# Phase copies and the convolution's way out of PSUM move from VectorE to ScalarE, and VectorE takes two more taps

## The chip, the cores and the metric

The program runs on the 8 cores of one Trainium2 chip. Each core works for itself on 128 tokens of the prompt (with the tokens ahead of them that it needs) and on one sample token; the cores exchange nothing. The metric is the time on the device in microseconds (us) of the slowest core.

## The reference

One step of a decoder with two layers; each is a mixer followed by a gated feed-forward part with a causal convolution of width 3. The first mixer is a Conformer convolution module, the second a sliding-window attention. Only the first concerns us:

```python
def _conv_module(h, hist, w_pw1, b_pw1, w_dw, b_dw, ln_g, ln_b, w_pw2, b_pw2):
    a = h @ w_pw1 + b_pw1
    glu = a[..., :D_MODEL] * jax.nn.sigmoid(a[..., D_MODEL:])
    ...
    full = jnp.concatenate([hist, glu], axis=1)
    c = jax.nn.silu(_layernorm(_causal_dwconv(full, w_dw, b_dw), ln_g, ln_b))
    return c @ w_pw2 + b_pw2, full[:, -(CONV_WIDTH - 1):]
```

D_MODEL is 1024 and CONV_WIDTH is 31, so the convolution adds 31 shifted copies of each channel, each with its own factor (a tap). All is float32.

## The kernel before

Channels lie on the 128 partitions, tokens along the free axis: 294 columns at the start (NX), 264 after the convolution (N0). The 1024 channels of the convolution module are eight tiles (KT), handled one after the other; a round is the work of one tile. Every engine has its program written out in order, with semaphores between the engines; there is no planner.

Weights come as float32 (RAW). ScalarE rounds a part to the high half HI (`split_hi`, L543), VectorE subtracts to get the low half LO (`split_lo`, L767); TensorE multiplies the high half with two parts of the activations (L1342, L1343) and the low half with one (L1350).

In round m TensorE makes the two products of tile m, a value and a gate, each 16 + 8 matmuls, and then the convolution of tile m-1 (`conv`, L1415). VectorE scales the two products (VA at L896, GA at L898), ScalarE takes the sigmoid of the gate (SG, L605), VectorE multiplies them and masks the history (GLU, L901 and L903).

The convolution is shared. VectorE does the first taps by itself: `taps_of`, L839 and L841, one operation on 128x260 for each tap, added up in ACC; eight in tiles 0 to 6 and four in tile 7 (DVE_STEPS counts pairs). TensorE does the rest with diagonal matrices of taps (TAPS, loaded by SyncE, two groups of 64 channels for each tile, three buffers). For it the columns of GLU are split into even and odd ones, the two phases, which lie on two halves of the partitions in XP, so that one matmul does two taps for both phases. Each group's phases are two copies: VectorE makes those of group 0 (`phases`, L827), ScalarE those of group 1 (`phases`, L589). Each matmul of these float32 operands stands as two records in the profile. The output lies in bank 6 of PSUM, phases on the partition halves, groups side by side, and is used again by the next tile: `conv(m)` waits for s_conv of tile m-1.

VectorE's `take_conv` (L847, L854) comes two rounds after the products of its tile: a small operation for the last columns, then four on 64x130 (two groups, two phases) that each add PSUM, bias and ACC into every other column of CONV. Then it adds up CONV and its square for the layer norm (L876, L883; the square is ScalarE's, L548). The first tile's mean is taken early (`first_mean`, L1423) and subtracted from all, which TensorE does ahead of the convolution of tile 1. After the last tile `add_sums` (L1429 to L1433) makes the means, and the layer norm, the second pointwise product and the rest of the network follow.

ScalarE's order in a round is: the split of the weights of round m+2, the sigmoid of tile m, the phases of tile m, the square of tile m-2.

Of the kernel before, what the change touches and what calls it, by code (L numbers as in the profile page):

```python
# [25 lines left out]
ALU = mybir.AluOpType  # L26
ACT = mybir.ActivationFunctionType
# [3 lines left out]
P = 128  # L31
D = 1024
KT = D // P
# [5 lines left out]
HIST = CW - 1  # L39
# [21 lines left out]
LAST = HALO + TOKENS  # L61
# [28 lines left out]
HALF = P // 2  # L90
PHASES = 2
STEPS = (CW + 1) // PHASES
DVE_STEPS = [4] * (KT - 1) + [2]
PE_STEPS = [range(n, STEPS) for n in DVE_STEPS]
TAPW = max(len(r) for r in PE_STEPS) * P
ROWS_IN, ROWS_OUT = LAST // PHASES, (LAST - HIST) // PHASES
# [6 lines left out]
PBDW = PTAP + KT * CW  # L103
# [48 lines left out]
def build(nc, a):  # L152
    ctx = ExitStack()
    with ctx:
        def sb(name, shape, dt=F32, stack=ctx):
            return stack.enter_context(nc.sbuf_tensor(name, shape, dt))

        def sem(name):
            return ctx.enter_context(nc.semaphore(name))
# [10 lines left out]
        PAR = sb("PAR", [P, NPAR])  # L170
# [10 lines left out]
        with ExitStack() as s:  # L181
            GLU = sb("GLU", [P, KT, NX], F32, s)
            CONV = sb("CONV", [P, KT, N0], F32, s)
# [6 lines left out]
            XP = sb("XP", [P, 2, 2, ROWS_IN], F32, s)  # L190
            TAIL = sb("TAIL", [P, KT, NX - LAST], F32, s)
            ACC = sb("ACC", [P, LAST - HIST], F32, s)
# [57 lines left out]
        PS = ctx.enter_context(nc.psum_tensor("PS", [P, 8, 512], F32))  # L250
# [3 lines left out]
        def par(i):  # L254
            return PAR[:, i:i + 1]
# [57 lines left out]
        def shifted(m):  # L313

            return (s_d, 1) if m == 0 else (s_conv, m + 1)
# [62 lines left out]
        s_glu = sem("glu_ready")  # L378
        s_hs = sem("sample_history_convolved")
        s_own = sem("dve_setup_step")  # L380
        s_xp = [sem("phases_of_first_group_ready"), sem("phases_of_second_group_ready")]
        s_taps = [sem(f"tap_matrices_loaded{i}") for i in range(SETS)]
        s_cpe = sem("conv_of_a_group_done")
        s_lop = sem("weight_lo_ready_from_pool")
        s_acc = sem("conv_dve_tap_added")
        s_conv = sem("conv_taken")
# [144 lines left out]
        def _(act):  # L531
            F_ = nc.scalar.activation

            def split_hi(u, part=None):
                if u >= NU:
                    return
                act.wait_ge(*raw_loaded(u))
                old = [x for x in range(u % PARTS, u, PARTS) if NPIECES[x]]
                if old:
                    gate_only = NPIECES[old[-1]] == 1  # L540
                    act.wait_ge(s_mm, TILE0[old[-1]] + (1 if gate_only else UNITS[old[-1]][3]))
                for lo, hi in pieces(u) if part is None else pieces(u)[part:part + 1]:
                    F_(HI[:, u % PARTS, lo:hi], raw_unit(u)[:, lo:hi], ACT.Copy).then_inc(s_hi, 1)  # L543

            def square(n, src):
                if n >= KT + SQS:
                    act.wait_ge(*square_used(n - SQS))
                F_(square_at(n, src.shape[-1]), src, ACT.Square).then_inc(s_sq, 1)  # L548
# [3 lines left out]
            def table(f):  # L552

                F_(UNREAD[:, len(loaded) % 2:len(loaded) % 2 + 1], EPSC, f)
                loaded.append(f)
# [28 lines left out]
            def phases(m):  # L584
                act.wait_ge(s_glu, m + 1)
                if m >= 2:
                    act.wait_ge(s_cpe, 2 * (m - 2) + 2)
                for b in range(PHASES):
                    last = F_(XP[b * HALF:(b + 1) * HALF, m % 2, 1, :], GLU[HALF:P, m, b:LAST:2], ACT.Copy)  # L589
                last.then_inc(s_xp[1], 1)  # L590

            def shifted_square(m):
                act.wait_ge(*shifted(m))
                square(KT + m, CONV[:, m, :])
# [4 lines left out]
            for m in range(KT):  # L599
                if m >= 1:  # L600
                    split_hi(U_PW1 + m + AHEAD)
                act.wait_ge(s_ev, 2 * m + 2)
                if m >= 2:
                    act.wait_ge(s_glu, m - 1)
                F_(SG[:, m % 2, :], GA[:, m % 2, :], ACT.Sigmoid, bias=par(PB1 + KT + m)).then_inc(s_sig, 1)  # L605
                phases(m)
                if m >= 2:
                    shifted_square(m - 2)
            shifted_square(KT - 2)
            table(ACT.Sqrt)  # L610
            shifted_square(KT - 1)

            act.wait_ge(s_var, 1)
# [144 lines left out]
        def _(dve):  # L758
            v = nc.vector
# [56 lines left out]
            bias = PAR[:, PBDW:PBDW + KT]  # L816
# [2 lines left out]
            dve.wait_ge(s_hs, 1)  # L819
            dve.wait_ge(s_mask, 16 * 2)  # L820

            def phases(m):

                if m >= 2:
                    dve.wait_ge(s_cpe, 2 * (m - 2) + 1)
                for b in range(PHASES):
                    last = v.tensor_copy(XP[b * HALF:(b + 1) * HALF, m % 2, 0, :], GLU[0:HALF, m, b:LAST:2])  # L827
                last.then_inc(s_xp[0], 1)

            taps_done = [0]  # L830

            def taps_of(m):

                for k in range(PHASES * DVE_STEPS[m]):
                    src, tap = GLU[:, m, k:k + LAST - HIST], par(PTAP + m * CW + k)
# [9 lines left out]
            def take_conv(m):  # L845

                v.scalar_tensor_tensor(CONV[:, m, LAST - HIST:N0], GLU[:, m, LAST:NX], par(PTAP + m * CW + HIST),  # L847
                                       TAIL[:, m, :], ALU.mult, ALU.add)
                dve.wait_ge(s_cpe, 2 * m + 2)
                dve.wait_ge(s_acc, taps_done[0])  # L850
                for g in range(2):
                    rows = slice(g * HALF, (g + 1) * HALF)
                    for b in range(PHASES):
                        last = v.scalar_tensor_tensor(CONV[rows, m, b:LAST - HIST:2],  # L854
                                                      PS[b * HALF:(b + 1) * HALF, 6, g * ROWS_OUT:(g + 1) * ROWS_OUT],
                                                      PAR[rows, PBDW + m:PBDW + m + 1], ACC[rows, b:LAST - HIST:2], ALU.add, ALU.add)
                last.then_inc(s_conv, 1)

            def first_mean_taken():

# [24 lines left out]
            for m in range(KT):  # L885
                if m >= 2:
                    take_conv(m - 2)
                if m >= 3:
                    add_conv(m - 2)
                if m >= 4:  # L890
                    add_square_of(m - 3)
                dve.wait_ge(s_mm, 2 * m + 1)
                if m >= 2:
                    dve.wait_ge(s_glu, m - 1)
                    dve.wait_ge(s_sig, m - 1)
                v.tensor_tensor(VA[:, m % 2, :], bank(2 * m, NX), RS[:, 0, :], ALU.mult).then_inc(s_ev, 1)  # L896
                dve.wait_ge(s_mm, 2 * m + 2)
                v.tensor_tensor(GA[:, m % 2, :], bank(2 * m + 1, NX), RS[:, 0, :], ALU.mult).then_inc(s_ev, 1)  # L898
                dve.wait_ge(s_ev, 2 * m + 2)
                dve.wait_ge(s_sig, m + 1)  # L900
                v.scalar_tensor_tensor(GLU[:, m, :], VA[:, m % 2, :], par(PB1 + m), SG[:, m % 2, :], ALU.add, ALU.mult).then_inc(s_glu0, 1)  # L901
                dve.wait_ge(s_glu0, m + 1)
                v.tensor_tensor(GLU[:, m, 0:HALO], GLU[:, m, 0:HALO], MASK[:, 0:HALO], ALU.mult).then_inc(s_glu, 1)  # L903
                dve.wait_ge(s_glu, m + 1)
                phases(m)
                if m == 2:
                    first_mean_taken()
                if m >= 1:
                    taps_of(m - 1)
                if m < KT - 1:  # L910
                    split_lo(U_PW1 + m + AHEAD, 0)
                    split_lo(U_PW1 + m + AHEAD, 1)
            take_conv(KT - 2)
            add_conv(KT - 2)
            add_square_of(KT - 3)
# [38 lines left out]
            for i in range(KT // 2):  # L954
                last = i == KT // 2 - 1
# [179 lines left out]
            for i in range(NGROUPS + 3):  # L1135
                m = Q_FIRST + i
# [185 lines left out]
        def _(pe):  # L1322
# [82 lines left out]

            def conv(m):
                if m >= 1:
                    pe.wait_ge(s_conv, m)
                for g in range(2):
                    n = 2 * m + g  # L1410
                    pe.wait_ge(s_xp[g], m + 1)
                    pe.wait_ge(s_taps[n % SETS], 16 * (n // SETS + 1))
                    out = PS[:, 6, g * ROWS_OUT:(g + 1) * ROWS_OUT]
                    for i, j in enumerate(PE_STEPS[m]):
                        last = mm(out, TAPS[:, n % SETS, i * P:(i + 1) * P], XP[:, m % 2, g, j:j + ROWS_OUT],  # L1415
                                  start=i == 0, stop=j == STEPS - 1)
                    last.then_inc(s_cpe, 1)
# [201 lines left out]
            for i in range(NGROUPS + 2):  # L1619
                m = Q_FIRST + i  # L1620
# [130 lines left out]
def tap_matrices(w):  # L1751

    taps = np.zeros((CW + 2, D), np.float32)
    taps[1:CW + 1] = w
    for m, n in enumerate(DVE_STEPS):
        taps[0:PHASES * n + 1, m * P:(m + 1) * P] = 0
# [101 lines left out]
```

## Time and profile before

| | |
|---|---|
| median of the runs | 550.91 us |
| the profiled execution | 549.86 us |
| its span on the slowest core (core 0) | 548.0 us |
| spans of cores 1 to 7 | 546.3, 546.0, 546.9, 545.2, 544.5, 547.3, 547.1 us |
| busy: TensorE, VectorE, ScalarE, GpSimd | 514.8, 397.9, 299.8, 175.0 us |
| mean granted TensorE clock, core 0 | 0.972 of full |

The span runs from the first to the last instruction of a core. Busy times are sums over the span; a stage can have another limit than the whole. The convolution module takes the first quarter.

### The profile page before, as it was taken

The numbers are of one execution on the slowest core, as the hardware profiler recorded it, in microseconds if no ns is written. First come the engines' busy times: TensorE is split into PE (matmuls) and PEld (weight loads), VectorE is DVE, ScalarE is ACT, GpSimd is POOL, SyncE is SP. The second block draws the span as 40 slices with busy tenths as digits, with TensorE's granted clock in tenths as the row PEclk, the third lists the DMA queues.
The fourth block names the chain that finished last, engine by engine and source line by source line (L and its number), as shares of the span: only waits on it lengthen the run. The fifth ranks groups of instructions, "written<-read, shape, count | busy, mean of one in ns | idle before, by whom it ended". The sixth has DMA issues, their size and how long they took to land.

```text
span 548.0 us, 11448 instructions; the slowest of 8 cores (544.5 to 548.0 us)
## 1 busy us (share of the span) xinstructions
PE 514.8 (94%) x4274; PEld 481.4 (88%) x4274; DVE 397.9 (73%) x810; ACT 299.8 (55%) x615; POOL 175.0 (32%) x257
## 2 busy tenths in 40 slices
PE   6998999975899999999999999999999999999984
PEld 4897999974898999999999999999889999998883
DVE  4769898868888777677676475536865888888653
ACT  5642222313456876766776353340586777777662
POOL 4000000007122564444444010131231344454694
PEclk8798999989699999999999999999999999999998
DMA  7994777660266655554576263176701999999931
GB/s 201 272 339 136 219 230 255 213 221 0 78 168 159 219 207 192 173 211 155 209 282 221 106 251 115 50 202 246 165 29 51 317 325 335 331 324 322 336 134 39
DMA packets 20464, 110.14 MB, mean 201 GB/s; under 512 B 4434, under 2 KB 6994, under 8 KB 10042
## 3 DMA queue, kind: packets, MB, share of 16 engines
q1 hardware_dynamic: 20410, 109.42, 61.4%
q8 instruction: 34, 0.56, 0.4%
q14 instruction: 20, 0.16, 0.1%
HBM read 107.96 MB, written 1.46 MB: 200 GB/s over the span
## 4 chain that ended last, share of the span: by engine, by line
PE 62%; DVE 19%; DMA 5%; issue 5%; ACT 3%; POOL 3%; SPq 3%; DVEq 0%; ACTq 0%; POOLq 0%
PE PS L1342 13%; PE PS L1343 13%; PE PS L1350 12%; PE PS L1381 6%; DVE ACC L841 4%; PE PS L1361 3%; DVE LO L767 3%; DMA RAW<-in_w_pw 3%; PE PS L1415 3%; PE PS L1528 2%; POOL LO L1221 2%; PE PS L1366 2%; DMA RAW<-in_w_dn 2%; PE PS L1614 2%; DVE CONV L854 2%
## 5 line engine op out<-in xcount | busy, mean ns | idle before, releaser
L767 DVE TENSOR_TENSOR LO<-RAW,HI 128x1024 bf16<-128x1024 f32 (+1 forms) x111 | 146.6, 1335 | 20.3 <-ACT HI L543 19.9
L543 ACT ACTIVATE HI<-RAW 128x1024 fp32r<-128x1024 f32 (+1 forms) x117 | 129.6, 1129 | 17.1 <-PE PS L1350 11.9
L1342 PE MATMUL PS<-HP,HI 128*128 128x262 f32 (+2 forms) x504 | 135.1, 300 | 0.0
L1343 PE MATMUL PS<-HP,HI 128*128 128x262 f32 (+2 forms) x504 | 129.0, 288 | 0.0
L1342 PEld LDWEIGHTS PS<-HP,HI 128*128 128x128 f32 x504 | 95.5, 190 | 1.1
L1343 PEld LDWEIGHTS PS<-HP,HI 128*128 128x128 f32 x504 | 95.2, 189 | 0.1
L1350 PE MATMUL PS<-HB,LO 128*128 128x262 bf16 (+2 forms) x504 | 68.9, 279 | 0.0
L1255 POOL TENSOR_TENSOR SL<-SL,RS 128x262 f32<-128x262 f32 (+1 forms) x44 | 42.0, 954 | 48.7 <-ACT SL L654 48.7
L1350 PEld LDWEIGHTS PS<-HB,LO 128*128 128x128 bf16 x504 | 44.3, 98 | 10.4
L1266 POOL TENSOR_TENSOR T<-T 128x262 f32<-128x262 f32 (+1 forms) x44 | 41.3, 939 | 34.1 <-ACT T L647 34.1
L1415 PE MATMUL PS<-XP,TAPS 128*128 128x130 f32 x392 | 48.4, 286 | 3.0 <-DVE CONV L854 3.0
L1415 PEld LDWEIGHTS PS<-XP,TAPS 128*128 128x128 f32 x392 | 47.8, 202 | 3.5 <-DVE CONV L854 3.2
L1342 PE MATMUL PS<-MIDH,HI 128*128 128x262 f32 x176 | 44.0, 288 | 0.0
L1343 PE MATMUL PS<-MIDL,HI 128*128 128x262 f32 x176 | 43.4, 285 | 0.0
L1236 POOL TENSOR_TENSOR CONV<-CONV,MU 128x264 f32<-128x264 f32 x4 | 3.5, 900 | 112.5 <-DVE MU L923 112.5
L990 DVE SCALAR_TENSOR_TENSOR T<-G,PAR,T 128x262 f32<-128x262 f32 (+1 forms) x44 | 18.7, 424 | 22.5 <-POOL T L1266 22.5
L1381 PE MATMUL PS<-HF,RAW 128*128 128x132 f32 x272 | 34.3, 278 | 0.0
L630 ACT ACTIVATE HP<-X,PAR 128x264 fp32r<-128x264 f32 (+1 forms) x16 | 8.2, 515 | 47.4 <-DVE X L792 35.2
L1342 PEld LDWEIGHTS PS<-MIDH,HI 128*128 128x128 f32 x176 | 33.3, 189 | 0.1
L1343 PEld LDWEIGHTS PS<-MIDL,HI 128*128 128x128 f32 x176 | 33.3, 189 | 0.0
L1381 PEld LDWEIGHTS PS<-HF,RAW 128*128 128x128 f32 x272 | 31.9, 189 | 0.0
L646 ACT ACTIVATE T<-G,PAR 128x262 f32<-128x262 f32 (+1 forms) x44 | 19.9, 452 | 20.4 <-DVE G L984 20.3
(199 smaller groups left out, 999.2 us busy)
## 6 DMA issues: line engine op xcount, KB each, us to landing
RAW<-in_w_in SPq DMA_DIRECT2D x39, 1024.0 KB, 6.5
RAW<-in_w_dn SPq DMA_DIRECT2D x15, 1408.0 KB, 8.5
RAW<-in_w_pw SPq DMA_DIRECT2D x11, 1024.0 KB, 9.1
TAPS<-in_w_taps SPq DMA_DIRECT2D x14, 768.0 KB, 6.5
XRAW<-in_w_in SPq DMA_DIRECT2D x5, 1024.0 KB, 6.8
RAW<-in_w_q SPq DMA_DIRECT2D x4, 1024.0 KB, 6.7
RAW<-in_w_o SPq DMA_DIRECT2D x3, 1024.0 KB, 5.3
RAW<-in_w_kv SPq DMA_DIRECT2D x2, 1024.0 KB, 5.4
```

Of the source, the lines that this page charges most:

```text
L543: F_(HI[:, u % PARTS, lo:hi], raw_unit(u)[:, lo:hi], ACT.Copy).then_inc(s_hi, 1)
L646: F_(T2[:, f % 2, :], G[:, f % 2, 1:n + 1], ACT.Copy, scale=ffn_par(l, f, 1))
L767: v.tensor_tensor(LO[:, u % PARTS, lo:hi], raw_unit(u)[:, lo:hi], HI[:, u % PARTS, lo:hi].bitcast(F32), ALU.subtract).then_inc(s_lo, 1)
L841: v.scalar_tensor_tensor(ACC[:, :], src, tap, ACC[:, :] if k else M0[:, 0:LAST - HIST], ALU.mult, ALU.add).then_inc(s_acc, 1)
L990: v.scalar_tensor_tensor(T1[:, f % 2, :], G[:, f % 2, SPARE:n], ffn_par(l, f, 2), T1[:, f % 2, :], ALU.mult, ALU.add).then_inc(s_c3, 1)
L1255: g.tensor_tensor(SL[:, f % 2, :], SL[:, f % 2, :], RS[:, 1, SPARE:n], ALU.mult).then_inc(s_sr, 1)
L1266: g.tensor_tensor(T1[:, f % 2, :], T1[:, f % 2, :], T2[:, f % 2, :], ALU.add).then_inc(s_c2, 1)
L1342: mm(out, HI[:, u % PARTS, w], hi[:, k, c:], start=k == 0, stop=False)
L1343: mm(out, HI[:, u % PARTS, w], lo[:, k, c:], start=False, stop=False)
L1350: last = mm(out, LO[:, u % PARTS, w], bf[:, k, c:], start=False, stop=k == kt - 1)
L1381: last = mm(bank(TILE0[u] + i, rhs.shape[2] - c), raw_unit(u)[:, w], rhs[:, k, c:], start=k == 0, stop=k == kt - 1)
L1415: last = mm(out, TAPS[:, n % SETS, i * P:(i + 1) * P], XP[:, m % 2, g, j:j + ROWS_OUT], start=i == 0, stop=j == STEPS - 1)
```

## The change

ScalarE makes the phase copies of both groups. It also takes the convolution out of PSUM: four operations (two groups, two phases) that add the bias, placed after the phases of the next tile. VectorE then adds ACC in one operation on all 260 columns; it no longer makes phases and does ten taps in tiles 0 to 6. TensorE therefore does 22 matmuls for such a tile instead of 24, and its next convolution waits for ScalarE's two semaphores (even and odd columns) instead of VectorE's. The last tile is shared: ScalarE takes the even columns, VectorE the odd ones with the old operation, and then VectorE adds ACC to the even ones. The tap matrices of a group are 704 KB instead of 768 KB in tiles 0 to 6.

```diff
-DVE_STEPS = [4] * (KT - 1) + [2]
+DVE_STEPS = [5] * (KT - 1) + [2]
...
@@ ScalarE
-                for b in range(PHASES):
-                    last = F_(XP[b * HALF:(b + 1) * HALF, m % 2, 1, :], GLU[HALF:P, m, b:LAST:2], ACT.Copy)
-                last.then_inc(s_xp[1], 1)
+                for g in range(2):
+                    for b in range(PHASES):
+                        last = F_(XP[b * HALF:(b + 1) * HALF, m % 2, g, :], GLU[g * HALF:(g + 1) * HALF, m, b:LAST:2], ACT.Copy)
+                    last.then_inc(s_xp, 1)
+
+            def conv_columns(m, b):
+
+                act.wait_ge(s_cpe, 2 * m + 2)
+                for g in range(2):
+                    own = slice(g * HALF, (g + 1) * HALF)
+                    last = F_(CONV[own, m, b:LAST - HIST:2], PS[b * HALF:(b + 1) * HALF, 6, g * ROWS_OUT:(g + 1) * ROWS_OUT], ACT.Identity,
+                              bias=PAR[own, PBDW + m:PBDW + m + 1])
+                last.then_inc((s_even, s_rest)[b], 1)
...
                 phases(m)
+                if m >= 1:
+                    conv_columns(m - 1, 0)
+                    conv_columns(m - 1, 1)
                 if m >= 2:
                     shifted_square(m - 2)
             shifted_square(KT - 2)
             table(ACT.Sqrt)
+            conv_columns(KT - 1, 0)
             shifted_square(KT - 1)
@@ VectorE
-            def phases(m):
-
-                if m >= 2:
-                    dve.wait_ge(s_cpe, 2 * (m - 2) + 1)
-                for b in range(PHASES):
-                    last = v.tensor_copy(XP[b * HALF:(b + 1) * HALF, m % 2, 0, :], GLU[0:HALF, m, b:LAST:2])
-                last.then_inc(s_xp[0], 1)
...
-                dve.wait_ge(s_cpe, 2 * m + 2)
                 dve.wait_ge(s_acc, taps_done[0])
-                for g in range(2):
-                    rows = slice(g * HALF, (g + 1) * HALF)
-                    for b in range(PHASES):
-                        last = v.scalar_tensor_tensor(CONV[rows, m, b:LAST - HIST:2],
-                                                      PS[b * HALF:(b + 1) * HALF, 6, g * ROWS_OUT:(g + 1) * ROWS_OUT],
-                                                      PAR[rows, PBDW + m:PBDW + m + 1], ACC[rows, b:LAST - HIST:2], ALU.add, ALU.add)
-                last.then_inc(s_conv, 1)
+                if m == KT - 1:
+                    dve.wait_ge(s_cpe, 2 * m + 2)
+                    for g in range(2):
+                        rows = slice(g * HALF, (g + 1) * HALF)
+                        v.scalar_tensor_tensor(CONV[rows, m, 1:LAST - HIST:2], PS[HALF:P, 6, g * ROWS_OUT:(g + 1) * ROWS_OUT],
+                                               PAR[rows, PBDW + m:PBDW + m + 1], ACC[rows, 1:LAST - HIST:2], ALU.add, ALU.add)
+                    even = CONV[:, m, 0:LAST - HIST:2]
+                    dve.wait_ge(s_even, m + 1)
+                    v.tensor_tensor(even, even, ACC[:, 0::2], ALU.add).then_inc(s_conv, 1)
+                else:
+                    dve.wait_ge(s_even, m + 1)
+                    dve.wait_ge(s_rest, m + 1)
+                    v.tensor_tensor(CONV[:, m, 0:LAST - HIST], CONV[:, m, 0:LAST - HIST], ACC[:, :], ALU.add).then_inc(s_conv, 1)
...
-                dve.wait_ge(s_glu, m + 1)
-                phases(m)
@@ TensorE
                 if m >= 1:
-                    pe.wait_ge(s_conv, m)
+                    pe.wait_ge(s_even, m)
+                    pe.wait_ge(s_rest, m)
                 for g in range(2):
                     n = 2 * m + g
-                    pe.wait_ge(s_xp[g], m + 1)
+                    pe.wait_ge(s_xp, n + 1)
```

## Rows read from the trace of the kernel before

**Rows 1.** Stretches of core 0: busy us (x instructions), clock, DMA share, GB/s.

```profile
18.00:30.00 12.00, 12.00 (x82) 10.53 (x81) 7.79 (x14) 7.10 (x10) 0.00 (x0) 0.95 0.97 286
46.70:50.00 3.30, 3.30 (x17) 3.30 (x17) 2.83 (x9) 1.50 (x5) 0.00 (x0) 0.50 0.00 0
90.16:101.89 11.73, 11.73 (x98) 11.17 (x97) 10.58 (x24) 3.59 (x6) 0.00 (x0) 1.00 0.72 229
```

**Rows 2.** Timeline of TensorE, core 0: start, us, line, operation.

```profile
94.69 5.52 PE L1415 MATMUL PS<-XP,TAPS 128*128 128x130 f32 x48
99.97 0.38 PE L1342 MATMUL PS<-HP,HI 128*128 128x294 f32 x1
```

**Rows 3.** Timeline of TensorE, core 0, last two convolutions and the mean.

```profile
106.41 5.52 PE L1415 MATMUL PS<-XP,TAPS 128*128 128x130 f32 x48
114.95 8.11 PE L1415 MATMUL PS<-XP,TAPS 128*128 128x130 f32 x56 [3.02 <-DVE CONV L854]
...
124.62 0.71 PE L1433 MATMUL PS<-CONV,CONST 128*128 128x264 f32 x2 [0.66 <-DVE CONV L854]
```

**Rows 4.** Timeline of VectorE, core 0, in the rounds.

```profile
59.68 0.47 DVE L898 TENSOR_TENSOR GA<-PS,RS 128x294 f32<-128x294 f32 x1 [1.37 <-PE PS L1350]
...
85.23 0.47 DVE L827 COPY XP<-GLU 64x145 f32<-64x145 f32 x2
...
86.26 3.64 DVE L841 SCALAR_TENSOR_TENSOR ACC<-GLU,PAR,ACC 128x260 f32<-128x260 f32 x7
...
92.22 1.45 DVE L854 SCALAR_TENSOR_TENSOR CONV<-PS,PAR,ACC 64x130 f32<-64x130 f32 x4
...
96.95 0.48 DVE L827 COPY XP<-GLU 64x145 f32<-64x145 f32 x2
```

**Rows 5.** Timeline of ScalarE, core 0, in the rounds.

```profile
85.23 0.68 ACT L589 ACTIVATE XP<-GLU 64x145 f32<-64x145 f32 x2 [1.02 <-DVE GLU L903]
...
86.26 1.99 ACT L543 ACTIVATE HI<-RAW 128x1024 fp32r<-128x1024 f32 x2
95.39 0.54 ACT L605 ACTIVATE SG<-GA,PAR 128x294 f32<-128x294 f32 x1 [7.14 <-DVE GA L898]
```

**Rows 6.** Timeline of VectorE, core 0, last two takings.

```profile
113.44 1.45 DVE L854 SCALAR_TENSOR_TENSOR CONV<-PS,PAR,ACC 64x130 f32<-64x130 f32 x4
...
123.11 1.46 DVE L854 SCALAR_TENSOR_TENSOR CONV<-PS,PAR,ACC 64x130 f32<-64x130 f32 x4 [4.87 <-PE PS L1415]
```

**Rows 7.** Timeline of TensorE, core 0, first mean.

```profile
45.55 0.68 PE L1423 MATMUL PS<-CONV,CONST 128*128 128x264 f32 x2 [2.63 <-DVE CONV L854]
```

**Rows 8.** Timeline of TensorE on core 4, last line on core 1.

```profile
45.58 0.68 PE L1423 MATMUL PS<-CONV,CONST 128*128 128x264 f32 x2 [0.95 <-DVE CONV L854]
...
113.45 6.52 PE L1415 MATMUL PS<-XP,TAPS 128*128 128x130 f32 x56 [3.15 <-DVE CONV L854]
...
121.52 0.71 PE L1433 MATMUL PS<-CONV,CONST 128*128 128x264 f32 x2 [0.66 <-DVE CONV L854]
...
112.48 9.38 PE L1415 MATMUL PS<-XP,TAPS 128*128 128x130 f32 x56 [3.12 <-DVE CONV L854]
```

**Rows 9.** Groups by form, core 0: busy us, mean ns, idle before.

```profile
L647 ACT ACTIVATE T<-G,PAR 128x132 f32<-128x132 f32 x22 | 10.6, 483 | 0.0
...
L690 ACT ACTIVATE VNA<-PS 128x128 f32<-128x128 f32 x10 | 2.6, 261 | 18.0 <-PE PS L1575 17.7
...
L1006 DVE TENSOR_TENSOR MIDP<-MF,MIDP 128x132 fp32r<-128x132 f32 x22 | 6.4, 290 | 0.4 <-ACT MIDP L658 0.4
...
L876 DVE TENSOR_TENSOR SUMC<-SUMC,CONV 128x264 f32<-128x264 f32 x5 | 2.2, 433 | 0.2
```

**Rows 10.** Chain of waits, core 0: start, us, what.

```profile
17.85 15.76 DMA RAW<-in_w_pw
```

**Rows 11.** Timeline of ScalarE, core 0, a table load.

```profile
127.76 1.28 ACT L624 ACT_TABLE_LOAD   x1
130.73 0.61 ACT L624 ACTIVATE CH<-CONV,PAR 128x264 fp32r<-128x264 f32 x1 [1.69 <-DVE CONV L933]
```

More of the change, by code:

```diff
@@ L380, in build @@
         s_own = sem("dve_setup_step")
-        s_xp = [sem("phases_of_first_group_ready"), sem("phases_of_second_group_ready")]
+        s_xp = sem("phases_ready")
+        s_even = sem("even_conv_columns_taken")
+        s_rest = sem("conv_columns_taken_by_act")
         s_taps = [sem(f"tap_matrices_loaded{i}") for i in range(SETS)]
```

## The prediction

> **What bounds the kernel now.** I read the granted clock and span of each core first: the eight spans lie within 544.5 and 548.0 us, and all cores run the same program, so core 0, the slowest, is read and the others serve as repeats. The chain of waits then tells where the convolution stage stands, and a table of stretches shows that in a round of the stage (one of eight channel tiles) TensorE is busy for the whole 11.73 us at full clock while VectorE is busy 10.58 and ScalarE 3.59 [rows 1]. The timeline of each engine gives the pace. On TensorE one convolution begins at 94.69 and the next at 106.41, 11.72 later; the first has 48 recorded matmuls (24 of the program) and the products of the next tile begin at 99.97, so 0.110 each [rows 2, 3]. VectorE's phase copies come back after the same 11.72, 85.23 to 96.95, and the one wait of VectorE for TensorE in the middle of the stage is 1.37 us at 59.68 [rows 4]. So both engines close their loop at 11.72; TensorE has no gap, VectorE has only a wait of some 0.7 for the sigmoid. ScalarE idles 7.14 us before each sigmoid [rows 5].
>
> Two places lie outside this balance. Before the last convolution (tile 7) TensorE stands still for 3.02 us until VectorE has taken tile 6 out of PSUM, and the 56 matmuls that follow take 8.11 [rows 3]; the taking runs 113.44 to 114.89 [rows 6]. After it, 1.56 us pass from the end of that convolution to the mean matmul at 124.62, most of it VectorE's four operations at 123.11 [rows 3, 6]. And the first mean waits 2.63 us for tile 0 on core 0, after which the clock was 0.50 of full, the 1.2 GHz level, from 46.7 to 50.0 [rows 1, 7]. The 8.11 has the same reason: core 4 had the same stall (3.15) and did these 56 matmuls in 6.52, while core 1 (3.12) needed 9.38 [rows 8].
>
> What follows the stage is one block: from the mean matmul to the end of the span core 0 needs 548.0 - 124.62 = 423.4 us, core 4 545.2 - 121.52 = 423.7 [rows 3, 8]. So I carry a shift at that matmul to the end unchanged.
>
> **The change part by part.** All times are for core 0 in the profiled execution: span 548.0, time 549.86, so 1.86 lie outside the span.
>
> TensorE. Two program matmuls, four recorded ones, fall away in tiles 0 to 6: 4 x 0.110 = 0.44 per round, so 11.28 instead of 11.72.
>
> VectorE per round. Removed: two phase copies, 0.47 and a gap of 0.04, and the four operations out of PSUM, 1.45 and a gap of 0.03 [rows 4]. Added: two taps of 3.64/7 = 0.52 each [rows 4] and one addition on 128x260, for which the nearest row is the 128x264 addition of 433 ns [rows 9], 0.46 with its gap. Sum -0.51 - 1.48 + 1.04 + 0.46 = -0.49, so 11.23. That is 0.05 under TensorE's new 11.28: TensorE keeps the pace, barely.
>
> ScalarE per round. Added: two phase copies at 0.34 [rows 5] and four column copies out of PSUM with a bias. No row shows this operation. From below, a plain copy of 128x128 out of PSUM took 261 ns; from above, an Identity with scale and bias on 128x132 took 483 [rows 9]. I take 0.37, nearer to the copy because the shape and the source are its own, so 1.47 for four (1.04 to 1.93). ScalarE goes from 3.6 to about 5.8 of 11.28. What matters is order: the columns of tile m-1 wait for the end of its convolution, and behind them stand the square of tile m-2, the split of the weights two rounds on (1.99 [rows 5]) and the next sigmoid, for which VectorE waits. Counted from the start of a convolution: 5.08 until it is done, 1.5 columns, 0.4 square, 2.0 split, so about 9.0; the next sigmoid is due a little later than 11.28 + 0.5. About 2.8 to 3.1 us of cover remain; the moved phases end long before the convolution does. The weights split late are read a round later, so that delay hides too. TensorE's next convolution now waits for the columns instead of VectorE's result; they are done some 4 us ahead of it. SyncE's queue keeps its order, only its tap transfers shrink by a twelfth in seven tiles.
>
> Start. On core 0 VectorE makes TensorE wait at the first mean [rows 7], so its 0.49 counts there. The round before it hangs on a weight transfer of 15.76 us that stands in the chain [rows 10]; two tap transfers ahead of it each lose 65 KB, at the 286 GB/s of that stretch, where the DMA engines are full, 0.46 us at most, nothing at least [rows 1]; I take 0.2.
>
> Tiles 1 to 5: 5 x 0.44 = 2.19.
>
> Tile 6 to tile 7. Now 114.95 - 106.41 = 8.54 [rows 3], through VectorE's taps of tile 6. After, VectorE is not asked: convolution 5.52 - 0.44 = 5.08, columns 1.47, two handovers of 0.05, together 6.65; saved 1.89 (1.4 to 2.3 by the bounds). The phases of tile 7, also needed, are done before the convolution of tile 6.
>
> Last convolution. The stall before it falls from 3.02 to about 1.6. A stall of 0.95 on core 4 was followed by a convolution of tile 1 at full clock, one of 2.63 on core 0 by the low clock [rows 7, 8], one of 3.1 by either [rows 8]. I take full clock, 6.52 instead of 8.11: 1.59 saved, nothing from the other side. VectorE has then ten taps of tile 6, the addition, four taps of tile 7 and its sums ahead of it, done about 1.4 us before this convolution ends. After it two VectorE operations out of PSUM (0.75) run beside two of ScalarE (0.78), then one addition on 128x130, by the 128x132 row 0.29 [rows 9]; with handovers 1.22 in place of 1.56, saved 0.34.
>
> Sum: 0.49 + 0.2 + 2.19 + 1.89 + 1.59 + 0.34 = 6.70. Span 541.3, time 543.2; against the median of 550.91 that is 1.4% less. Core 4, which loses nothing to the clock now, comes to 545.2 - 0.49 - 2.19 - 1.89 - 0.34 = 540.3, so the cores lie close together.
>
> Identity has not run beside Sigmoid before. If each needed its own table, two loads of 1.28 came into every round. The one load in this stage shows what that does: it began at 127.76, as soon as its predecessor ended, while the activation behind it waited until 130.73 [rows 11], so ahead of an idle stretch it is hidden; 2.6 us would just fit into the cover. The Trainium skill (ScalarE: Activation LUTs, section Table sets: the hidden batching unit) says that cheap functions such as copy and identity sit in every set; that would make it nothing. No row of this trace shows it for Sigmoid.
>
> **The rivals.**
> The low clock comes back. The stall of 1.6 lies between 0.95 and 2.63, and one core of eight is enough. Price 1.59 on core 0, up to 9.38 - 6.52 = 2.86: 544.8 to 546.1. For it: cores 0 and 1 have it now. Against: the stall is halved, and core 4 kept its clock through the whole one.
>
> VectorE takes the pace. Its margin is 0.05 per round; if the addition or the taps cost 0.5 more, the rounds stay at 11.72 and 2.19 is lost: 545.4.
>
> More is given back. The first stall shrinks as well; if core 0 keeps its clock in tile 1 (a price of about the 1.59 above, of which one us counts until another core is the slowest), about 542; with the cheap ends of the bounds 541.
>
> ScalarE becomes the bound, and the kernel slower. The place is its queue between the columns and the next sigmoid. The point: the cover of about 3 us a round must be used up, and then the rounds must reach 12.6 us, where 5 x 0.88 = 4.4 eat what the start, tile 6 to 7 and the last convolution give; at 13.0 the time is about 551.8. That needs 4.4 us more per round than I count, 1.1 on each column copy; the dearest row gives 0.11. ScalarE is the dearer engine for such work here: a phase copy takes 0.34 there and 0.24 on VectorE [rows 4, 5]. The Trainium skill (ScalarE: Activation LUTs, section Rules for kernel authors) says to do additions, products and the like on VectorE and not on ScalarE; by that rule the trade loses. The trace agrees on the price and not on the outcome, as long as ScalarE idles 7.14 a round.
>
> **How the numbers follow.** Forecast 0.57, low clock 0.19, VectorE 0.11, more given back 0.09, ScalarE and slower 0.04. The predicted time is the likeliest case, 543.2. The range holds the first four: from 541.0 to 547.0, the upper end with the low clock and half of the VectorE case together. About 2% is what a measurement of this kernel can tell from no change, 539.9 to 561.9. Faster needs 3.3 us more than my sum, more than all cheap ends together: 0.05. Slower by 2% needs rounds of 15 us or so: 0.03. Within: 0.92.
>
> **What would show it.** TensorE's tiles at a distance of 11.28, with 44 matmuls in a convolution; VectorE's round without waits beyond the sigmoid and a small one for TensorE; ScalarE idle before each sigmoid by 2 to 4 us; 6.6 to 6.7 from the start of tile 6's convolution to tile 7's, with ScalarE as the releaser; the last convolution at about 6.5; some 423.5 us after the mean matmul. Wrong: a sigmoid that starts late because ScalarE still splits weights, a wait of VectorE for columns, a table load between sigmoids, the clock at 0.50 in the last convolution, or a later stage that gives the shift back.

## The result, and the profile after

The changed kernel takes 543.73 us (median) beside 551.22 us of the kernel before on the same chip. That is 7.5 us less by the medians and 1.25% less by the ratio, 0.9875 with the interval 0.985 to 0.9901: clear of the noise, and inside the 2% that count as no change here. The forecast was 543.2, range 541.0 to 547.0. The profiled execution took 544.18 us; the span of its slowest core, now core 6, is 542.4 us, the others lie between 538.5 and 541.9. In the second group of the experiments below, cores 4 to 7 ran at a granted clock of about 0.85 in every execution, so cores 0 to 3 (0.94 to 0.97) are compared there, by the slowest of their spans and without one execution in which they too fell to 0.82.

One round of the stage on core 6, in the table of stretches (time, then busy us and instructions of TensorE, its weight loads, VectorE, ScalarE, GpSimd; clock, DMA share, GB/s):

```profile
92.54:103.86 11.32, 11.32 (x94) 10.75 (x93) 10.02 (x20) 5.72 (x12) 0.00 (x0) 1.00 0.63 225
```

Beside [rows 1] the round is 0.41 shorter, TensorE is still busy for all of it at full clock, VectorE has lost 0.56 and ScalarE gained 2.13. The timeline of TensorE on core 6 (start, duration, line, operation, and in brackets the idle time before it with what ended it):

```profile
92.54 5.07 PE L1427 MATMUL PS<-XP,TAPS 128*128 128x130 f32 x44
103.86 5.07 PE L1427 MATMUL PS<-XP,TAPS 128*128 128x130 f32 x44
110.61 6.49 PE L1427 MATMUL PS<-XP,TAPS 128*128 128x130 f32 x56 [1.68 <-ACT CONV L600]
118.31 0.71 PE L1445 MATMUL PS<-CONV,CONST 128*128 128x264 f32 x2 [0.31 <-DVE CONV L866]
```

Set this against [rows 2, 3]: 44 matmuls in place of 48, a start every 11.32, the stall before the last convolution down from 3.02 to 1.68 with ScalarE as its releaser, 56 matmuls in 6.49 and not in 8.11, and 1.21 in place of 1.56 from the end of that convolution to the mean. All eight cores did the last convolution in 6.49 to 6.56.

VectorE on core 6, in a round and at the end:

```profile
90.90 0.42 DVE L870 TENSOR_TENSOR CONV<-CONV,ACC 128x260 f32<-128x260 f32 x1
...
92.74 0.47 DVE L911 TENSOR_TENSOR GA<-PS,RS 128x294 f32<-128x294 f32 x1 [0.24 <-PE PS L1361]
93.89 0.53 DVE L914 SCALAR_TENSOR_TENSOR GLU<-VA,PAR,SG 128x294 f32<-128x294 f32 x1 [0.68 <-ACT SG L617]
...
117.21 0.73 DVE L862 SCALAR_TENSOR_TENSOR CONV<-PS,PAR,ACC 64x130 f32<-64x130 f32 x2 [1.81 <-PE PS L1427]
117.96 0.29 DVE L866 TENSOR_TENSOR CONV<-CONV,ACC 128x130 f32<-128x130 f32 x1
```

It waits 0.24 a round for TensorE, so its own loop is about 11.08; and it stands ready 1.81 before the last convolution ends. ScalarE on core 6:

```profile
83.48 1.40 ACT L592 ACTIVATE XP<-GLU 64x145 f32<-64x145 f32 x4 [1.02 <-DVE GLU L916]
86.33 1.55 ACT L600 ACTIVATE CONV<-PS,PAR 64x130 f32<-64x130 f32 x4 [1.45 <-PE PS L1427]
...
88.24 2.00 ACT L545 ACTIVATE HI<-RAW 128x1024 fp32r<-128x1024 f32 x2
93.24 0.54 ACT L617 ACTIVATE SG<-GA,PAR 128x294 f32<-128x294 f32 x1 [3.00 <-DVE GA L911]
...
112.54 1.28 ACT L556 ACT_TABLE_LOAD   x1
```

The four columns took 1.55, 0.39 each. Of the 7.14 idle before each sigmoid [rows 5], 3.00 are left. After one at 20.62, the next table load on this core stands at 112.54, ahead of the square root; there is none between the sigmoids of the rounds. The Trainium skill (ScalarE: Activation LUTs, section Table sets: the hidden batching unit) has identity in every set; these rows agree.

One place came out against the forecast: the first mean. TensorE on core 0, then on core 4:

```profile
28.33 5.07 PE L1427 MATMUL PS<-XP,TAPS 128*128 128x130 f32 x44
43.68 1.22 PE L1435 MATMUL PS<-CONV,CONST 128*128 128x264 f32 x2 [3.87 <-DVE CONV L870]
44.70 7.29 PE L1427 MATMUL PS<-XP,TAPS 128*128 128x130 f32 x44
...
33.28 5.07 PE L1427 MATMUL PS<-XP,TAPS 128*128 128x130 f32 x44
44.55 0.61 PE L1435 MATMUL PS<-CONV,CONST 128*128 128x264 f32 x2
44.99 5.08 PE L1427 MATMUL PS<-XP,TAPS 128*128 128x130 f32 x44
```

Core 0 waited 3.87 here (2.63 before [rows 7]) and did the mean in 1.22 instead of 0.68. Its next 44 matmuls took 7.29, where core 4 needed 5.08. The granted clock of core 0 in that stretch was

```profile
44.70:51.99 7.29, 7.29 (x47) 7.29 (x46) 6.61 (x16) 1.49 (x5) 0.00 (x0) 0.69 0.19 46
```

0.69 on the average. Cores 3, 5 and 6 waited 3.31, 2.83 and 4.03, core 2 0.98, and cores 1, 4 and 7 not at all. The chain of waits on core 0 shows why (start, us, what):

```profile
16.89 15.47 DMA RAW<-in_w_pw
...
32.38 2.01 ACT HI L545 x2
...
43.20 0.35 DVE CONV L870
...
43.68 1.22 PE PS L1435 x2
```

The time of the first mean hangs on the weight transfer, ScalarE's split and VectorE's taps, not on TensorE. From the landing of that transfer to the mean it is 43.68 - 32.36 = 11.32, where it was 45.55 - 33.61 = 11.94 [rows 7, 10]: VectorE's part shrank by 0.62. But TensorE had begun its first convolution at 28.33, 2.71 earlier than before, so the wait grew although its end came earlier. In the kernel before, core 0 had these rows:

```profile
31.04 5.52 PE L1415 MATMUL PS<-XP,TAPS 128*128 128x130 f32 x48
...
46.07 7.17 PE L1415 MATMUL PS<-XP,TAPS 128*128 128x130 f32 x48
```

The convolution after the mean was slow there before the change too, 7.17 where the same 48 matmuls take 5.52 in the rounds. The early start goes back to the clock in the first product of tile 0. The stretch from 13 to 18 us on core 0, before and then changed:

```profile
13.00:18.00 5.00, 4.66 (x13) 3.73 (x14) 4.76 (x11) 2.54 (x3) 0.82 (x1) 0.50 0.93 287
13.00:18.00 5.00, 4.84 (x24) 3.71 (x25) 4.46 (x10) 2.64 (x4) 0.53 (x1) 1.00 0.99 304
```

The granted clock was 0.50 before and 1.00 now, and TensorE did 24 matmuls here instead of 13. In the changed kernel cores 0, 3 and 6 had 1.00 here and core 5 had 0.60; they began their first convolution at 28.33 to 29.91, and they are the four that waited 2.83 and more. The other four had 0.50 and began at 32.23 to 33.43. The change edits nothing that TensorE does ahead of this convolution, and with the taps alone, without the moves, one core also had 1.00 and began at 27.94. So I put the early start down to this one execution and not to the change. That is argued, not shown, and what gives a core the one clock or the other stays open.

### The profile page after: what moved, and what is told of

It is laid out like the page before. It is cut to its first block, busy times and chain, and to the rows that moved or that the text cites. A ratio compares the mean times of both kernels' runs of the same rounds, so it can differ in the third digit from the quotient of the medians.

```text
span 542.4 us, 11415 instructions; the slowest of 8 cores (538.5 to 542.4 us)
## 1 busy us (share of the span) xinstructions
PE 509.5 (94%) x4246; PEld 476.8 (88%) x4246; DVE 392.8 (72%) x786; ACT 317.1 (58%) x661; POOL 174.7 (32%) x257
## 4 chain that ended last, share of the span: by engine, by line
PE 71%; DVE 10%; DMA 5%; issue 4%; POOL 3%; ACT 3%; SPq 3%; DVEq 0%; ACTq 0%; POOLq 0%
PE PS L1353 15%; PE PS L1354 15%; PE PS L1361 14%; PE PS L1427 7%; PE PS L1392 6%; PE PS L1372 3%; DMA RAW<-in_w_pw 3%; PE PS L1540 2%; DVE LO L783 2%; DMA RAW<-in_w_dn 2%; POOL LO L1232 2%; PE PS L1377 2%; PE PS L1626 2%; ACT HI L545 2%; DVE HP L788 1%
## 5 line engine op out<-in xcount | busy, mean ns | idle before, releaser
L1427 PEld LDWEIGHTS PS<-XP,TAPS 128*128 128x128 f32 x364 | 43.5, 198 | 2.4 <-ACT CONV L600 1.8
L1427 PE MATMUL PS<-XP,TAPS 128*128 128x130 f32 x364 | 44.0, 282 | 1.7 <-ACT CONV L600 1.7
L849 DVE SCALAR_TENSOR_TENSOR ACC<-GLU,PAR,ACC 128x260 f32<-128x260 f32 x66 | 32.3, 490 | 2.3
```

The costliest lines, as they stand in the source:

```text
L849: v.scalar_tensor_tensor(ACC[:, :], src, tap, ACC[:, :] if k else M0[:, 0:LAST - HIST], ALU.mult, ALU.add).then_inc(s_acc, 1)
```

## The experiments

Eleven experiments ran, in three groups on three chips. Two of them are the changed kernel itself and one repeats another, as references on their chip. The kernels of a group share the runs of the kernel before, which took 549.61 us in the first group and 549.3 us in the third.

**The moves without the taps.** The changed kernel with eight taps on VectorE as before:

```diff
-DVE_STEPS = [5] * (KT - 1) + [2]
+DVE_STEPS = [4] * (KT - 1) + [2]
```

> The changed kernel with eight taps on VectorE instead of ten; all moves to ScalarE stay. Theory (TensorE sets the pace of the rounds): a round is again 48 recorded matmuls of convolution, 11.72 us, VectorE's wait for TensorE grows from 0.23 to about 1.7 a round; the five rounds and tile 6 cost 6 x 0.40 = 2.4 more than the changed kernel, the start gives back up to 1.0 on cores that stall at the first mean, so 545 to 546 us. The stage still has the short handover to the last convolution and its full clock. Rival (VectorE sets the pace): two taps less shorten a round by up to 1.04, so 543 us or less.

Measured: 544.76 us, ratio 0.9911 (0.9881 to 0.9941). TensorE on core 1, then VectorE there:

```profile
81.85 5.52 PE L1427 MATMUL PS<-XP,TAPS 128*128 128x130 f32 x48
93.57 5.52 PE L1427 MATMUL PS<-XP,TAPS 128*128 128x130 f32 x48
```

```profile
82.05 0.46 DVE L911 TENSOR_TENSOR GA<-PS,RS 128x294 f32<-128x294 f32 x1 [1.69 <-PE PS L1361]
```

The rounds are those of before, 11.72, and VectorE now waits 1.69 in each. So moving work off VectorE makes no round shorter: TensorE is the bound. What it gives, 4.9 us, lies largely at the end of the stage (tile 6 to 7 in 7.19, the last convolution in 6.49 on all cores).

**The taps without the moves.** The kernel before with ten taps on VectorE:

```diff
-DVE_STEPS = [4] * (KT - 1) + [2]
+DVE_STEPS = [5] * (KT - 1) + [2]
```

> The kernel before with ten taps on VectorE instead of eight and no move. Theory (both loops stood at 11.72, so TensorE's relief is worth something only with VectorE's): VectorE's round becomes 11.72 + 1.04 = 12.76 and sets the pace; five rounds cost 5.2 more, the way to the first mean and the taps ahead of the last convolution 1.04 each: 551 + 7.3 = 558 us, and TensorE waits 1.4 in each round. Rival (TensorE's four matmuls are the gain by themselves): rounds of 11.3, 548.5 us.

Measured: 556.78 us, ratio 1.0128 (1.0084 to 1.0172). TensorE on core 4:

```profile
84.41 5.18 PE L1415 MATMUL PS<-XP,TAPS 128*128 128x130 f32 x44 [1.17 <-DVE CONV L854]
97.18 5.18 PE L1415 MATMUL PS<-XP,TAPS 128*128 128x130 f32 x44 [1.18 <-DVE CONV L854]
```

A round takes 12.77, and TensorE, with less to do, waits 1.18 of it for VectorE. The stall before the last convolution grew to 5.37 and that convolution took 7.94 to 9.24. Alone the taps cost 7.2 us and the moves give 4.9; together they give about 7 (6.9 by the ratio on this chip). The two parts don't add: the taps are worth something only on a VectorE that the moves have cleared.

**The last stall put back.** The last convolution of the changed kernel also waits for VectorE's result of tile 6, as before the change:

```diff
                 if m >= 1:
                     pe.wait_ge(s_even, m)
                     pe.wait_ge(s_rest, m)
+                if m == KT - 1:
+                    pe.wait_ge(s_conv, m)
```

> The changed kernel, but the last convolution also waits until VectorE has added its accumulator to tile 6, as in the kernel before. Theory (the handover by ScalarE is worth some 1.5 us and, by the shorter stall, the clock of the last convolution): the stall before it grows from 1.68 to about 3.2, and on some cores the 56 matmuls take 8 to 9.4 instead of 6.5, so 543.7 + 1.5 + (1.5 to 2.9) = 546.7 to 548.1 us. Rival (the clock of the last convolution has nothing to do with the stall): 6.5 everywhere and 545.2 us.

Measured: 545.77 us, ratio 0.9938 (0.9914 to 0.9962); the changed kernel would be at 542.7 on this chip by its own ratio. TensorE on core 0, then on core 7:

```profile
108.23 9.15 PE L1429 MATMUL PS<-XP,TAPS 128*128 128x130 f32 x56 [3.33 <-issue]
...
109.67 6.49 PE L1429 MATMUL PS<-XP,TAPS 128*128 128x130 f32 x56 [3.32 <-issue]
```

The stall is 3.32 to 3.33 on every core, and seven of eight then take 7.95 to 9.49 for the same 56 matmuls, core 7 alone 6.49. Nothing else in the kernel differs, and in two profiles of the changed kernel, with a stall of 1.67 to 1.69, none of the sixteen cores was slow (6.49 to 6.56). So the longer stall brings the low clock, though not on every core. The cost of about 3 us is the low end of the 3.0 to 4.4 that I had expected.

**The first mean out of the way.** In the changed kernel TensorE makes the first mean between the two groups of tile 1's convolution, 22 recorded matmuls later:

```diff
+                    if m == 1 and g == 0:
+                        first_mean()
...
-                if m == 2:
-                    first_mean()
```

> The changed kernel with the matmul of the first mean placed between the two groups of tile 1's convolution instead of ahead of it; nothing else. On cores 0, 3, 5 and 6 of the changed kernel TensorE waits 2.8 to 4.0 us there while its next convolution is ready to go, and then runs it at the low clock. Theory: on these cores half of the convolution fills the stall, the rest waits some 1.5 us, the clock stays full, the third gate product is no longer waited for by VectorE (2.5 us now), and the cores come down by 2.5 to 4 us to the level of the others, which stay at 538.5 to 539.7: span 540, time 541 to 542 us. Rival (the stall is only moved, since VectorE's chain sets the start): no change from 543.7 us.

Measured: 541.45 us, ratio 0.985 (0.9814 to 0.9886). Only core 0 still waits:

```profile
41.24 2.62 PE L1427 MATMUL PS<-XP,TAPS 128*128 128x130 f32 x22
44.26 0.68 PE L1437 MATMUL PS<-CONV,CONST 128*128 128x264 f32 x2 [0.41 <-DVE CONV L870]
44.78 2.62 PE L1427 MATMUL PS<-XP,TAPS 128*128 128x130 f32 x22
```

It waits 0.41, and both groups run at full clock. But core 0 was also the only core here that began its first convolution early (29.92; the others 32.48 to 33.77), so on the others there was no stall to take away. To see whether the time is real, the third group ran the changed kernel and this one again, side by side.

> The changed kernel again, as the reference for the two next ones on the same chip: ratio 0.9875, 6 to 7.5 us under the kernel before.

> The kernel with the first mean between the two groups, again, beside the changed kernel. Theory: where cores of the changed kernel stall at the first mean it takes 1 to 3 us off the slowest core; where none stalls it changes nothing, as the mean then only comes 2.5 us later and VectorE uses up its wait for TensorE. Rival (the stall is only moved): the ratio of the changed kernel, 0.9875.

Measured: the changed kernel 542.78 us, ratio 0.9878 (0.9856 to 0.99); the other 542.16 us, 0.9867 (0.9846 to 0.9888). The difference of 0.6 us is not clear of the noise. The rows say why it is small: in the profiled execution of this changed kernel only core 4 had the stall and the low clock behind it (2.44, then 6.70 for 44 matmuls; core 0 waited 1.63 and kept the clock). Core 4 had begun its first convolution at 29.64, and the slowest core, 3, had begun at 34.09 and never waited. The stall costs the kernel time only where a core that has it is the last to end: not here, but in the first profile of the changed kernel, where the stalled cores 0, 3 and 6 ended last (541.4 to 542.4, core 5 540.4, the others 538.5 to 539.7).

**How much ScalarE bears.** In the second group ScalarE takes the columns of tiles 0 to 5 several times, the extra times into a buffer that nobody reads: twice more (3.1 us a round, shown here) and four times more (6.2, with a 4 for the 2):

```diff
+                if m < KT - 2:
+                    ...
+                    for i in range(2):
+                        for g in range(2):
+                            own = slice(g * HALF, (g + 1) * HALF)
+                            last = F_(EXTRA[own, i, b:LAST - HIST:2], PS[...], ACT.Identity, bias=PAR[...])
```

> The changed kernel itself, as the reference for the others of this chip: ratio 0.9875 as before, 6 to 7.5 us under the kernel before. On cores that stall more than 2.5 us at the first mean tile 1's convolution takes 7 us, on the others 5.1; the last convolution takes 6.5 on all.

> The changed kernel; in tiles 0 to 5 ScalarE takes the same columns twice more into a scratch tile that nobody reads, 8 operations of 0.39, 3.1 us more per round. Theory (ScalarE has a cover of about 3 us ahead of each sigmoid): the idle time before the sigmoid goes from 3.0 to about 0, the rounds stay at 11.32 or gain 0.1, and the time stays within 0.7 of the changed kernel. Rival (work on ScalarE costs as such, since its operations stand in the way of the sigmoid): 5 rounds x 3.1 = 15 us more.

> The same with four more takings, 6.2 us more per round. Theory: ScalarE becomes the bound. If only the idle time before the sigmoid is cover, a round is 11.3 + 3.2 = 14.5 us; if the wait before the columns (1.45) is used up too, 13.1. Five rounds more by 9 to 16: 552 to 560 us, slower than the kernel before. Rival (ScalarE never sets the pace): no change.

The medians of the slowest span among cores 0 to 3: before 551.7 us, changed 545.35, with 3.1 more 545.3, with 6.2 more 558.6. ScalarE on core 2, with 3.1 more and then with 6.2 more:

```profile
88.49 1.99 ACT L547 ACTIVATE HI<-RAW 128x1024 fp32r<-128x1024 f32 x2
90.38 0.52 ACT L629 ACTIVATE SG<-GA,PAR 128x294 f32<-128x294 f32 x1
```

```profile
81.74 0.76 ACT L612 ACTIVATE CONV<-PS,PAR 64x130 f32<-64x130 f32 x2
82.53 3.08 ACT L606 ACTIVATE EXTRA<-PS,PAR 64x130 f32<-64x130 f32 x8
85.64 0.76 ACT L612 ACTIVATE CONV<-PS,PAR 64x130 f32<-64x130 f32 x2
```

In the first the idle time before the sigmoid is gone and the rounds stay at 11.32: these 3.00 us of idle time, the cover, were just used up, at no cost. In the second ScalarE runs on without a gap where it had waited for the convolution, and TensorE on core 2 waits in every round:

```profile
73.48 5.15 PE L1439 MATMUL PS<-XP,TAPS 128*128 128x130 f32 x44 [1.47 <-issue]
86.49 5.15 PE L1439 MATMUL PS<-XP,TAPS 128*128 128x130 f32 x44 [1.45 <-issue]
...
119.69 8.14 PE L1439 MATMUL PS<-XP,TAPS 128*128 128x130 f32 x56 [1.97 <-ACT CONV L612]
```

The convolution at 86.49 begins 0.09 after ScalarE's last columns end (85.64 + 0.76). The rounds take 13.02, 1.70 more than in the changed kernel, for 6.14 of extra work (16 operations of 0.384). So 4.44 of it cost nothing: the 3.00 before the sigmoid, and the 1.45 that ScalarE had waited before the columns. This is the rival of a ScalarE that becomes the bound. It begins between 3.1 and 6.2 us more a round, by this sum at about 4.45 and not at the cover of 3 us that the prediction counted; 6.2 more make the kernel slower than before by 6.9 us of span. The 12.9 us by which this core's last mean comes later than in the changed kernel are 2.45 up to the convolution of tile 1, five rounds of 1.6 to 1.7, 0.4 in the last taking and 1.65 in the last convolution. The Trainium skill (ScalarE: Activation LUTs, section Rules for kernel authors) sends additions to VectorE and not to ScalarE. In these runs such work on ScalarE cost nothing as long as its idle time covered it, and lengthened the rounds by what went beyond.

**Two taps more.** VectorE does twelve taps in tiles 0 to 6:

```diff
-DVE_STEPS = [5] * (KT - 1) + [2]
+DVE_STEPS = [6] * (KT - 1) + [2]
```

> The changed kernel with twelve taps on VectorE instead of ten. Theory (VectorE's margin is 0.23 a round): VectorE's round becomes 11.09 + 1.04 = 12.13 and sets the pace, TensorE waits about 1.2 a round; five rounds cost 4.0, the way to the first mean up to 1.0, and tile 6's convolution gives back 0.4: about 547.5 us. Rival (TensorE's matmuls alone count): rounds of 10.9, 541.5 us.

Measured on cores 0 to 3 of the second group: 550.8 us of span, 5.5 more than the changed kernel. The size was about what I had expected, the way was not. TensorE on core 2, then VectorE there:

```profile
77.89 4.63 PE L1427 MATMUL PS<-XP,TAPS 128*128 128x130 f32 x40
88.78 4.63 PE L1427 MATMUL PS<-XP,TAPS 128*128 128x130 f32 x40
...
110.87 8.18 PE L1427 MATMUL PS<-XP,TAPS 128*128 128x130 f32 x56 [6.59 <-ACT CONV L600]
```

```profile
82.83 0.53 DVE L914 SCALAR_TENSOR_TENSOR GLU<-VA,PAR,SG 128x294 f32<-128x294 f32 x1 [0.68 <-ACT SG L617]
94.88 0.53 DVE L914 SCALAR_TENSOR_TENSOR GLU<-VA,PAR,SG 128x294 f32<-128x294 f32 x1 [0.68 <-ACT SG L617]
```

I had expected a wait of 1.2 in every round. TensorE keeps its own 10.87 to 10.89 without a wait, VectorE's loop is 12.05, and the lag adds up until the last convolution. That one needs the phases of tile 7, which ScalarE makes from VectorE's late GLU, and the columns of tile 6, which stand behind these phases in ScalarE's order: one stall of 6.59, and the low clock behind it. A wait that doesn't show in the rounds can stand at the end of them.

**The last stall taken away.** On top of the moved mean, the last convolution gets a PSUM bank of its own (5), so that it need not wait until tile 6 is taken; the sums of squares go to bank 6:

```diff
+CONV_BANK = [6] * (KT - 1) + [5]
...
-                if m >= 1:
+                if 1 <= m < KT - 1:
                     pe.wait_ge(s_even, m)
                     pe.wait_ge(s_rest, m)
...
+                pe.wait_ge(s_even, KT - 1)
+                pe.wait_ge(s_rest, KT - 1)
-                mm(PS[:, 5, 0:N0], MEAN, SUMQ[:, :], start=True, stop=False).then_inc(s_sum, 1)
+                mm(PS[:, 6, 0:N0], MEAN, SUMQ[:, :], start=True, stop=False).then_inc(s_sum, 1)
```

> The same with the last convolution in another bank of PSUM, so that it needn't wait for ScalarE to take tile 6 (the sums of the squares use the old bank instead). Theory: the stall of 1.68 before the last convolution goes; VectorE is then ready just as it ends, so 1.3 to 1.7 us less than the kernel with the mean between the groups on every core. Rival (VectorE's taps of tile 7 and its sums are late and take the stall's place): 0 to 0.5 us less.

Measured: 541.04 us, ratio 0.9845 (0.9824 to 0.9866), in the third group: the lowest of all. It is 1.7 below the changed kernel there and 1.1 below the kernel with the mean between the groups, but its interval overlaps those of both. TensorE on core 3, on core 4 (the mean alone), then on core 0:

```profile
98.92 11.33 PE L1428 MATMUL PS<-XP,TAPS 128*128 128x130 f32 x100
...
112.14 0.71 PE L1450 MATMUL PS<-CONV,CONST 128*128 128x264 f32 x2 [0.47 <-DVE CONV L867]
...
113.60 0.71 PE L1450 MATMUL PS<-CONV,CONST 128*128 128x264 f32 x2 [0.31 <-DVE CONV L867]
...
100.81 8.20 PE L1428 MATMUL PS<-XP,TAPS 128*128 128x130 f32 x72
110.50 3.37 PE L1428 MATMUL PS<-XP,TAPS 128*128 128x130 f32 x28 [1.49 <-DMA TAPS<-in_w_taps]
115.06 0.71 PE L1450 MATMUL PS<-CONV,CONST 128*128 128x264 f32 x2 [0.31 <-DVE CONV L867]
```

On cores 3 and 7 the last two convolutions are one run of 100 matmuls, and the way from tile 6's convolution to the mean is 13.22 and 13.13, where the changed kernel needs 14.44. On the other six cores the second half of the last convolution waits 0.22 to 1.49 for its taps, a transfer that the old stall had hidden. The least of these waits is on core 4, whose way is 12.99 (from 100.61). So 1.2 to 1.5 came on cores 3, 4 and 7, 0.9 on core 1 and 0.2 to 0.6 on the other four, and not the expected 1.3 to 1.7 on every core. Behind the transfer stands VectorE: on cores 3 and 7, where the taps were in time, the mean waits 0.47 for it.

## Why the prediction was right, and where it was not

The forecast lies 0.5 us from the median. On core 0 the last mean came 6.67 earlier, where the sum had 6.70. The two experiments with the parts alone show the mechanism in the rounds, TensorE and VectorE closing their loops together. That the two sums agree so closely is partly luck: two misses at the start cancel, and the clock of the last convolution was a choice. By its own steps:

**TensorE's rounds**, 0.44 each by the sum, gave 0.40 to 0.41 (11.72 to 11.32). The convolution and its handover shrank by 0.45; the products of the next tile took 6.49 from their first matmul to the next convolution, 6.44 before. Where those 0.05 come from stays open.

**VectorE's margin** was put at 0.05 and is 0.24. The addition was right: 0.45 from its start to the next one's, 0.46 counted. The rest is mostly two gaps that the sum took as fixed: from the masking to the next operation 0.36 became 0.25, and from the sum of squares to VA 0.46 became 0.35. The rival in which VectorE sets the pace thus stayed further off than the sum said; two taps more and VectorE's loop is the longer one (12.05).

**ScalarE** was right in its order and in the idle time before the sigmoid: columns 0.39 each (0.37 predicted), 3.00 idle (2.8 to 3.1 predicted), no table load. The two kernels with extra columns show that idle time is what hides them. The cover as a whole was larger than the rival's price had it, as the 1.45 before the columns counts too.

**Tile 6 to tile 7**: 6.75, predicted 6.65. The columns, 1.55 instead of 1.47, are most of the difference.

**The last convolution** was the step with the widest bounds. The full clock was chosen, not derived: no row of the kernel before had a stall near 1.6. The choice held on all eight cores, here and in the profile of the third group. That the length of the stall matters is shown by the kernel that puts it back; one core of eight kept the full clock even so.

**The end**: 1.21 from the last convolution to the mean, predicted 1.22; VectorE ready 1.81 before, predicted 1.4.

**The start is the step that failed.** The sum counted 0.49 of VectorE and 0.2 of a shorter transfer at the first mean, and 0.44 in tile 1, and a rival had the stall shrink. Instead the stall grew on core 0, and four cores had more than 2.8, where two had more than 2.6 before. Measured on core 0: the convolution of tile 1 began 1.37 earlier. Of that 0.96 is the weight transfer, issued at 16.89 instead of 17.85 [rows 10], 0.29 its shorter time, and 0.62 the way from it to the mean, while 0.5 was lost to the low clock in the mean itself. The 0.96 can't be put down to the change: in the kernel before, this transfer starts anywhere from 16.81 to 18.51 on the eight cores. Behind the stall, now 3.87, tile 1 took 13.53 from its convolution to the next, 13.41 before, in place of 0.44 less. Together that is 1.37 - 0.12 = 1.25, where the sum had 0.49 + 0.2 + 0.44 = 1.13: the early transfer made up for the gain that tile 1 lost to the clock, and that is luck. Without the early transfer core 0 would have gained about 5.7 by this count. I had read the stall as VectorE's delay; it is the difference of two times that both move, and TensorE's moved more, by its clock in the first product.

**The later stages** gave nothing back beyond 0.6: from the last mean to the end of the span 541.9 - 117.95 = 423.95 on core 0, predicted 423.5.

## What to carry to other kernels

When two engines close their loops at the same time, shorten both in one change: the moves alone took 4.9 us off and none of it in the rounds, the taps alone cost 7.2, and both together took about 7 off. Work may go to an engine on which it is dearer as long as that engine's idle time is longer than the work. Count it in the engine's own order, and count both the wait before its input and the idle time before the next result that others need: 1.45 and 3.00 here, and the rounds grew only by what went beyond both. Look for what a stall hides: behind the one at the last convolution stood a transfer, 0.22 to 1.49 us late on six of eight cores once it was gone.

## What the runs showed of the hardware

Behind a stall TensorE's clock came at either level, and the length alone does not tell which. Behind 1.67 to 1.69 the 56 matmuls of the last convolution took 6.49 to 6.56 on all eight cores in two profiles of the changed kernel. Behind 3.32 to 3.33 one core of eight took 6.49 and the others 7.95 to 9.49; behind 5.37 all took 7.94 to 9.24. In between, 1.63 at the first mean was followed by 44 matmuls in 5.08, 2.44 by 6.70 and 2.83 by 6.30. In the kernel with 6.2 us more on ScalarE, 2.07 to 2.10 at the first mean was followed by 5.08 on one core and by 6.73 on two; and 1.97 to 1.98 at its last taking, after rounds with a wait of about 1.5 each, by 6.49 on one core and by 8.14 on three.

The same program had a granted clock of 0.50 on some cores and 1.00 on others in its first product (13 to 18 us), and so these cores began their first convolution up to 5.1 us apart (28.33 and 33.43).

I had not expected either that one engine can run ahead of its supplier for a whole stage and pay once: with twelve taps TensorE went from round to round in 10.87 to 10.89 beside a VectorE at 12.05, and then stood still for 6.59.
